# Query product per unit of two token tiles in the mixing stage, with a new order of its prologue

**Profile.** One profiled execution on the slowest core, in us unless ns is written; L12 is line 12 of the kernel. 1 busy time (PEld: TensorE's weight loads), 2 busy tenths in 40 slices (PEclk: granted clock), 3 DMA queues, 4 the chain that ended last, 5 costly groups with the idle time before them and its releaser, 6 DMA issues. The chain is left out here.

```text
span 4276.2 us, 51827 instructions
## 1 busy us (share of the span) xinstructions
PE 3736.6 (87%) x19454; PEld 2804.1 (66%) x19454; DVE 2002.8 (47%) x3063; ACT 1547.6 (36%) x2582; POOL 600.3 (14%) x921
## 2 busy tenths in 40 slices
PE   7999976799999784778689967699999999999997
PEld 6777853555656662442478844487887888788775
DVE  4143325777865786322454254534443443443333
ACT  3243423354444444211243242323433432442232
POOL 2001000354556100213121000000000000000000
PEclk9999985899999787867699977899999999999998
DMA  4233221310110213626454114633332333332222
GB/s 149 85 108 123 88 81 34 92 48 22 39 42 21 79 41 130 226 94 185 118 142 131 37 68 167 205 99 103 119 123 94 128 123 96 106 120 88 73 85 72
DMA packets 266349, 425.86 MB, mean 100 GB/s; under 512 B 48755, under 2 KB 154594, under 8 KB 264642
## 3 DMA queue, kind: packets, MB, share of 16 engines
q1 hardware_dynamic: 221430, 297.26, 21.9%
q0 software_dynamic: 35424, 119.86, 9.3%
q10 hardware_dynamic: 9248, 5.46, 0.5%
HBM read 337.99 MB, written 86.60 MB: 99 GB/s over the span
## 5 line engine op out<-in xcount | busy, mean ns | idle before, releaser
L2900 DVE TENSOR_TENSOR ff_wl<-ff_w_raw,ff_w 128x2048 fp32r<-128x2048 f32 x128 | 293.4, 2292 | 309.5 <-ACT ff_w L2788 308.6
L2692 PE MATMUL ff_p<-ff_h,ff_wl 128*128 128x512 f32 x1024 | 402.6, 393 | 31.5 <-DVE ff_wl L2900 23.5
L2753 PE MATMUL ff_p<-ff_w,ff_yl 128*128 128x512 f32 x1024 | 404.4, 395 | 12.3 <-DVE ff_yl L2910 9.6
L2753 PE MATMUL ff_p<-ff_wl,ff_yh 128*128 128x512 f32 x1024 | 401.4, 392 | 0.0
L2753 PE MATMUL ff_p<-ff_w,ff_yh 128*128 128x512 f32 x1024 | 401.3, 392 | 0.0
L2692 PE MATMUL ff_p<-ff_h,ff_w 128*128 128x512 f32 x1024 | 400.4, 391 | 0.0
L2692 PE MATMUL ff_p<-ff_hl,ff_w 128*128 128x512 f32 x1024 | 400.4, 391 | 0.0
L1617 ACT ACTIVATE att_e<-att_p 128x512 f32<-128x512 f32 (+3 forms) x432 | 205.1, 509 | 308.8 <-PE att_p L1505 305.7
L2788 ACT ACTIVATE ff_w<-ff_w_raw 128x2048 fp32r<-128x2048 f32 x128 | 244.6, 1911 | 150.2 <-PE ff_p L2753 113.0
L1669 DVE TENSOR_REDUCE att_mx<-att_p 128x1 f32<-128x512 f32 (+3 forms) x432 | 230.2, 573 | 84.6 <-PE att_p L1536 59.9
L2910 DVE TENSOR_TENSOR ff_yl<-ff_y,ff_yh 128x512 fp32r<-128x512 f32 x256 | 171.5, 689 | 202.3 <-ACT ff_yh L2802 202.3
(11 more groups left out here) (742 smaller groups left out, 7616.3 us busy)
## 6 DMA issues: line engine op xcount, KB each, us to landing
ff_w_raw<-in_w_ff SPq DMA_DIRECT2D x128, 1024.0 KB, 5.3
att_raw<-scratch_feat SPq DMA_DIRECT2D x72, 256.0 KB, 4.2
scratch_feat<-proj_f SPq DMA_DIRECT2D x68, 256.0 KB, 2.0
smp_fox_kv<-in_cache_fox_kv SPq DMA_DIRECT2D x64, 256.0 KB, 5.4
smp_fox_kv<-in_cache_fox_kv POOLq DMA_DIRECT2D x64, 256.0 KB, 6.0
proj_w_raw<-in_w_in POOLq DMA_DIRECT2D x24, 512.0 KB, 4.3
proj_w_raw<-in_w_in POOLq DMA_DIRECT2D x40, 256.0 KB, 4.0
proj_x<-in_x_prompt POOLq DMA_DIRECT2D x16, 512.0 KB, 4.4
```

The source lines that it names most:

```text
L2692: last = mm(p[:, bank, :], lhs(a, c), b[:, c, :], start=(c == 0 and a is wl), stop=(c == KC - 1 and a is w and b is h))
L2753: last = mm(bank, a[:, v % NY, cols], b[:, U % 2, o:o + 512], start=(q == 0 and s == 0 and a is yl), stop=(q == UB - 1 and s == 3 and a is ...
L2900: v_.tensor_tensor(wl[:, U % 2, :], w_raw[:, U % 2, :], w[:, U % 2, :].bitcast(F32), ALU.subtract).then_inc(w_lo, 1)
```

**Timings so far.**

| what | value |
|---|---|
| median of three runs | 4271.49 us |
| profiled execution's own time | 4277.97 us |
| its span | 4276.2 us, mean granted clock 0.908 |
| PE busy over the span | 3736.6 us (87%) |
| query matmuls, 128 columns (three groups x256) | mean 284 to 286 ns of one |
| their starts in the stage's tail, PEclk near a half | 0.21 us apart, with 128 columns and with 32 |
| PE in 2430 to 2465 us | 27.99 us busy, PEclk 0.62 |
| first query matmul; last instruction that takes a query (start) | 2178.2 us; 2461.4 us |

**Computes.**

```python
def _mix_residual(x, o_a, o_b, o_c, o_d, W, l):
    gm = W['g_mix'][l]
    groups = jnp.concatenate([
        _rms(o_a.reshape(B, L, GROUP_W), gm[:GROUP_W]),
        o_b.astype(x.dtype),
        _rms(o_c.reshape(B, L, GROUP_W), gm[2 * GROUP_W:3 * GROUP_W]),
        _rms(o_d, gm[3 * GROUP_W:])], axis=-1)
    y = groups @ W['w_out'][l]                  # 1024 x 1024
    return x + _rms(y, W['norms'][l, 1])

def _cross_and_ffn(x, xa_kv, W, l):
    h = _rms(x, W['norms'][l, 2])
    q = (h @ W['xa_wq'][l])                     # 1024 x 256
    ...
```

**Modification.** The query product is made once per unit of 256 tokens: `hh`, `hl` and `qT` hold one unit and are no longer double-buffered, and the 48 matmuls have 256 columns on their moving side. Its output moves to the banks of `p_s` that the sums use, with waits to match. In the prologue the first loads change places, the two engines take the splits of the output weights and the recurrence's steps in another order, the query weights are loaded behind the recurrence's stores, and they are split in the loop, beside the first two tiles.

```diff
...
             sh = SampleHgrn(nc, r, home, I, O, S, K, p_y[:, 1, :], p_turn[:])
             w_last = r.sb("w_last", [P, D], home=home)
         tmp, xn = r.sb("tmp", [P, D]), r.sb("xn", [P, 2, D])
-        hh, hl, qT = r.sb("hh", [P, 2, KC, P], F32R), r.sb("hl", [P, 2, KC, P], F32R), r.sb("qT", [P, 2, 2, P])
+        hh, hl, qT = r.sb("hh", [P, KC, UW], F32R), r.sb("hl", [P, KC, UW], F32R), r.sb("qT", [P, 2, UW])
         w_loaded, wq_loaded, c_loaded = r.sems("w_loaded", KC), r.sem("wq_loaded"), r.sem("c_loaded")
         gm_loaded = r.sem("gm_loaded")
         raw_loaded, nsa_loaded, x_loaded = r.pool_sem("raw_loaded"), r.pool_sem("nsa_loaded"), r.pool_sems("x_loaded", XR)
-        x_stored, q_stored = r.sems("x_stored", XR), r.sems("q_stored", 2)
+        x_stored, q_stored = r.sems("x_stored", XR), r.sem("q_stored")
         w_hi, w_lo, q_scaled, q_hi, q_lo = (r.sem(n) for n in ("w_hi", "w_lo", "q_scaled", "q_hi", "q_lo"))
         combined, squared, added, summed, ln_g, rs_done, scaled, y_hi, y_lo = (r.sem(n) for n in (
             "combined", "squared", "added", "summed", "ln_g", "rs_done", "scaled", "y_hi", "y_lo"))
...
                 src = I["x_prompt"][tile(n), :] if n < N - 1 else I["x_sample"]
                 pool.dma_start(x[0:rows(n), n % XR, :], src).then_inc(x_loaded[n % XR], 16)
 
+            load_raw(0)
             load_nsa(0)
-            load_raw(0)
             sh.set_masks(pool)
             load_nsa(1)
             load_x(0)
...
                 sp.dma_start(w_raw[c % 4], I["w_out"][c * P:(c + 1) * P, :]).then_inc(w_loaded[c], 16)
             sp.dma_start(gpost[:], I["norms"][1].partition_broadcast(P)).then_inc(c_loaded, 16)
             sp.dma_start(gnext[:], I["norms"][2].rearrange("(c p) -> p c", p=P), allow_slow_non_contiguous=True).then_inc(c_loaded, 16)
+            sh.store(sp)
             sp.wait_ge(w_lo, 7)
             sp.dma_start(q_raw, I["xa_wq"].rearrange("(c p) n -> p c n", p=P)).then_inc(wq_loaded, 16)
-            sh.store(sp)
-
-            def store_q(n):
-                sp.wait_ge(q_out, n + 1)
-                sp.dma_start(S["xa_q"][:, tile(n)].rearrange("(c p) t -> p c t", p=P), qT[:, n % 2, :, 0:rows(n)]
-                             ).then_inc(q_stored[n % 2], 16)
+
+            def store_q(u):
+                sp.wait_ge(q_out, u + 1)
+                sp.dma_start(S["xa_q"][:, unit(u)].rearrange("(c p) t -> p c t", p=P), qT[:, :, 0:width(u)]).then_inc(q_stored, 16)
 
             for n in range(N):
                 sp.wait_ge(x_done, n + 1)
                 sp.dma_start(S["x1"][tile(n), :], x[0:rows(n), n % XR, :]).then_inc(x_stored[n % XR], 16)
-                if n >= 3:
-                    store_q(n - 3)
-            for n in range(N - 3, N):
-                store_q(n)
+                if n % TU == 0 and n >= 2 * TU:
+                    store_q(n // TU - 2)
+            store_q(NU - 2)
+            store_q(NU - 1)
             for k in range(XR):
                 sp.wait_ge(x_stored[k], 16 * ((N - 1 - k) // XR + 1))
-            for k in range(2):
-                sp.wait_ge(q_stored[k], 16 * ((N - 1 - k) // 2 + 1))
+            sp.wait_ge(q_stored, 16 * NU)
 
         @block.tensor
         def _(pe):
...
                 pe.wait_ge(added, u + 1)
                 if u:
                     pe.wait_ge(ln_g, u)
+                if u >= 3:
+                    pe.wait_ge(q_out, u - 2)
                 for g in range(3):
                     last = mm(p_s[:, g * UW:g * UW + width(u)], K["ones"][:], sq[:, g, 0:width(u)], start=True, stop=True)
                 last.then_inc(summed, 1)
...
                                                K["ident"][0:rows(n), 0:rows(n)])
                 last.then_inc(turned, 1)
 
-            def query(n):
-                pe.wait_ge(h_lo, n + 1)
-                if n == 0:
+            def query(u):
+                pe.wait_ge(h_lo, min(TU * u + 2, N))
+                pe.wait_ge(ln_g, min(u + 3, NU))
+                if u == 0:
                     pe.wait_ge(q_lo, 1)
                 else:
-                    pe.wait_ge(q_out, n)
+                    pe.wait_ge(q_out, u)
                 for g in range(2):
-                    out = p_s[:, 3 * UW + g * P:3 * UW + g * P + rows(n)]
+                    out = p_s[:, g * UW:g * UW + width(u)]
                     for c in range(KC):
                         for k, (weight, part) in enumerate(((qh, hh), (ql, hh), (qh, hl))):
-                            last = mm(out, weight[:, c, g * P:(g + 1) * P], part[:, n % 2, c, 0:rows(n)],
+                            last = mm(out, weight[:, c, g * P:(g + 1) * P], part[:, c, 0:width(u)],
                                       start=(c == 0 and k == 0), stop=(c == KC - 1 and k == 2))
                 last.then_inc(q_mm, 1)
 
...
             sums(0)
             sh.values(pe)
             sh.norm(pe)
-            for i in range(N + 2):
+            for i in range(N + 1):
                 if i < N:
                     product(i)
                 if 1 <= i <= N:
                     turn(i - 1)
-                if i >= 2:
-                    query(i - 2)
+                if i % TU and i > TU:
+                    query(i // TU - 1)
                 if i % TU == 0 and i // TU + 1 < NU:
                     sums(i // TU + 1)
+            query(NU - 1)
 
         @block.scalar
         def _(act):
...
 
             def h_high(n):
                 act.wait_ge(turned, n + 1)
-                if n >= 2:
-                    act.wait_ge(q_mm, n - 1)
+                if n >= TU:
+                    act.wait_ge(q_mm, n // TU)
                 turned_rows = p_turn[:].rearrange("p (c q) -> p c q", c=KC)[:, :, 0:rows(n)]
-                s.activation(hh[:, n % 2, :, 0:rows(n)], turned_rows, ACT.Copy).then_inc(h_hi, 1)
-
-            def take_query(n):
-                act.wait_ge(q_mm, n + 1)
-                if n >= 2:
-                    act.wait_ge(q_stored[n % 2], 16 * (n // 2))
-                s.activation(qT[:, n % 2, :, 0:rows(n)], p_s[:, 3 * UW:].rearrange("p (c q) -> p c q", c=2)[:, :, 0:rows(n)],
+                s.activation(hh[:, :, n % TU * P:n % TU * P + rows(n)], turned_rows, ACT.Copy).then_inc(h_hi, 1)
+
+            def take_query(u):
+                act.wait_ge(q_mm, u + 1)
+                if u:
+                    act.wait_ge(q_stored, 16 * u)
+                s.activation(qT[:, :, 0:width(u)], p_s[:, 0:2 * UW].rearrange("p (c q) -> p c q", c=2)[:, :, 0:width(u)],
                              ACT.Copy, scale=QSCALE).then_inc(q_out, 1)
 
             sh.decays(act)
-            square(0)
             high(0)
             high(1)
+            square(0)
+            high(2)
             root(0)
-            high(2)
             y_high(0)
             high(3)
             sh.root(act)
             for c in range(4, KC):
                 high(c)
-            act.wait_ge(q_scaled, 1)
-            s.activation(qh[:], q_raw, ACT.Copy).then_inc(q_hi, 1)
             act.wait_ge(sh.done, 2)
-            act.wait_ge(sh.stored, 64)
-            for i in range(N + 3):
+            for i in range(N + 2):
                 u = (i + 1) // TU
                 if 1 <= i <= N:
                     first(i - 1)
...
                     h_high(i - 2)
                 if i % TU == 0 and u + 1 < NU:
                     square(u + 1)
-                if i >= 3:
-                    take_query(i - 3)
+                if i % TU == 0 and i > TU and i // TU - 2 < NU:
+                    take_query(i // TU - 2)
                 if 1 <= i <= N:
                     second(i - 1)
                 if i % TU and u < NU:
                     y_high(u)
+                if i == 1:
+                    act.wait_ge(q_scaled, 1)
+                    s.activation(qh[:], q_raw, ACT.Copy).then_inc(q_hi, 1)
+                    act.wait_ge(sh.stored, 64)
+            take_query(NU - 1)
 
         @block.vector
         def _(dve):
...
             def h_low(n):
                 dve.wait_ge(h_hi, n + 1)
                 turned_rows = p_turn[:].rearrange("p (c q) -> p c q", c=KC)[:, :, 0:rows(n)]
-                v.tensor_tensor(hl[:, n % 2, :, 0:rows(n)], turned_rows, hh[:, n % 2, :, 0:rows(n)].bitcast(F32), ALU.subtract
-                                ).then_inc(h_lo, 1)
+                at = slice(n % TU * P, n % TU * P + rows(n))
+                v.tensor_tensor(hl[:, :, at], turned_rows, hh[:, :, at].bitcast(F32), ALU.subtract).then_inc(h_lo, 1)
 
             sh.differences(dve)
+            low(0)
+            sh.factors(dve)
+            low(1)
             combine(0)
-            sh.factors(dve)
+            sh.weigh(dve)
             add(0)
-            low(0)
-            low(1)
-            sh.weigh(dve)
+            low(2)
             scale(0)
-            low(2)
-            sh.gather(dve)
             y_low(0)
             low(3)
+            sh.gather(dve)
+            low(4)
             sh.outputs(dve)
-            for c in range(4, KC):
```

(18 more changed lines are left out.)

**Effect.** Change in run time: -1.2%.

The changed kernel takes 4226.95 us, median of four runs (4217.16 to 4235.58), against 4273.17 us before (4271.3 to 4288.73). The ratio is 0.9876, 95% interval 0.9856 to 0.9895: 1.2% faster, or 0.0124 x 4273 = 53 us. Medians and ratio differ by 7 us because the runs of either kernel spread over 17 to 18 us.

What follows compares the result with a forecast made beforehand. TensorE was taken to bound the mixing stage from the second tile on. Gains of 36 us from the queries and 5 us from the prologue made 41 us, 4271.5 - 41 = 4230 us, 8 times in 10 within 4216 to 4250 us.

Steps and rivals of the forecast that it cites:

- main term: Query matmuls before the last product: seven queries per unit replace fourteen per tile, 34 to 38 us less.
- Two smaller terms: Prologue before the sums of unit 1, 5 us of gain; queries behind the last turn, two as before, no gain counted.
- TensorE bounds the stage from the second tile on: Mixing stage: TensorE busy all the time at full clock, VectorE and ScalarE less than half, so saved issue saves time.
- The prologue gives 5 us, 0 to 10: Before the sums of unit 1, TensorE idles 11.75 us; moving the query weights' split back gains 5 us, 0 to 10.
- The tail brings nothing: Behind the last turn two queries remain, as before; no gain was counted.
- The way to slower: Mixing stage: TensorE waits for norms, clock halves; six tiles cost 68 us, 4298 us; slower by over 0.5%: 0.03.

**Why the prediction was right.**

The forecast was 4230 us, 41 us less than before, within 4216 to 4250 us; measured were 4226.95 us and a gain of 46 us by the medians, 53 us by the ratio. The mechanism was the right one, and its main term came out within the range stated for it. Two smaller terms were too low by 6 us each. That the median still lies well inside the range owes something to luck: the stage itself gained 52 us, which from 4271.5 us makes 4219 us, 3 us above the lower bound.

**The main cause: a query matmul costs nearly the same with 256 moving columns as with 128, because with 128 its weight load paces it, so one query per 256 tokens has little more than half the cost.** Right. The forecast took 0.111 to 0.122 us for a matmul of 256 columns, and 34 to 38 us of gain up to the last product; the traces show 0.120 us against 0.111 us, and 35.1 us less between the sums of unit 1 and the end of the last product. From its first start to the start of what follows, a query takes 5.39 us before and 5.83 us after; fourteen and seven of them make 14 x 5.39 - 7 x 5.83 = 34.6 us. The rest is two small terms that nearly cancel: the sums of unit 1 and the product behind them take 2.0 us less, since they no longer begin at half clock, and a new gap costs 1.5 us.

Two runs show that it is the count of loads. With everything as in the changed kernel but each query made of two halves of 128 columns, the starts were 0.11 us apart again, the part between the sums of unit 1 and the last product took 281.3 us in place of 244.0 us, and the kernel took 4275.53 us against 4278.65 us before (ratio 0.999, 0.998 to 1.0): the prologue's gain was in it, and half as many matmuls again behind the last turn took it back. With the kernel before and 64 instead of 128 weight columns in most query matmuls, the starts were 0.06 us apart at unchanged moving columns (one run, 4232.43 us). The Trainium skill, page "TensorE: Matmul & The Clock Gate", section "LDWEIGHTS (loading the stationary operand)", gives the load as the number of weight columns divided by 1.2, in ns, whatever the rows: 107 ns for 128 columns and 53 ns for 64. The traces agree at full clock, with 111 and 60 ns between starts; at half clock they show 213 and 107 ns, which the figure does not give. Whether load or moving columns set the 0.120 us at 256 is not shown: half of the 0.233 us of a matmul with 512 columns is 0.117 us, as near to it as the load.

**TensorE bounds the stage from the second tile on.** Right: in the steady 204.5 us after the change it is busy for 204.50 us at clock 1.00. The new waits (a single buffer of turned rows, one more condition on the sums) cost nothing there: ScalarE now waits up to 5 us for a query before it copies the next turned rows, but the product behind it lasts 11 us. The one new gap is 1.47 us before the second turn, in the first tiles, where VectorE now also scales and splits the query weights.

**The prologue gives 5 us, 0 to 10.** Too low: the sums of unit 1 start 11.0 us earlier, counted from the start of the stage, and the new prologue alone made the kernel 11 us faster (ratio 0.9974, 0.9962 to 0.9987). The step that failed is "the weights now load behind the stores, and VectorE waits for them before the first tile's post-norm"; the forecast gives no working for the 5 us that it leaves. The issue of the two groups of stores took 5.87 and 3.36 us on the queue before the change, and 1.02 and 0.82 us in its new place. It was over at 2128.75 us, while the load of the query weights also waits for a split of the output weights, which ended at 2130.35 us: the stores did not hold it up at all. The load was issued 57.6 us into the stage, against 54.9 us before, and VectorE waited 0.52 us for it in place of 7.53 us. What makes the sums early is VectorE's order: it prepares unit 1 from 2131.40 us on, directly behind the splits of the output weights, where before it did so from 2145.87 us on, behind the query weights. The whole idle time of 11.75 us went away; the first product starts 1.6 us later in the stage and takes 0.9 us less, as its clock rises earlier (0.83 on average in place of 0.78), which leaves the 11.0 us.

**The tail brings nothing.** The forecast said of the two queries behind the last turn that they remain as before, and put no gain on them. Their count did remain, but the tail fell from 31.5 to 25.3 us. 2.1 us come from ScalarE's order: before, it copied the query of tile 14 ahead of the last tile's second norm, and waited 3.61 us for that query; after, that norm waits only for VectorE, and the last turn starts 6.9 us behind the last product in place of 9.0 us. ScalarE, before the change and then after it:

```profile
2436.14 0.39 ACT L4653 ACTIVATE mix_qT<-mix_p_s 128x256 f32<-128x256 f32 x1 [3.61 <-PE mix_p_s L4574]
2436.42 1.04 ACT L4630 ACTIVATE mix_squares<-mix_x 32x1024 f32<-32x1024 f32 x1
...
2385.91 1.05 ACT L4632 ACTIVATE mix_squares<-mix_x 32x1024 f32<-32x1024 f32 x1 [1.75 <-DVE mix_x L4741]
```

The other 4.1 us are the clock: the last two queries took 17.4 us in place of 21.5 us. The windows of the changed kernel, from the first of these queries to the end:

```profile
core 0: us, PE busy (x) PEld busy (x) DVE busy (x) ACT busy (x) POOL busy (x), PEclk, DMA share, GB/s
...
2389.00:2395.00 6.00, 6.00 (x31) 5.93 (x31) 0.00 (x0) 0.00 (x0) 0.00 (x0) 0.50 0.01 3
2395.00:2400.50 5.50, 4.39 (x38) 4.21 (x37) 0.42 (x1) 0.87 (x2) 0.00 (x0) 1.00 0.13 47
2400.50:2407.00 6.50, 6.30 (x36) 6.19 (x35) 0.00 (x0) 0.16 (x1) 0.00 (x0) 0.60 0.00 1
```

The granted clock rose from 1.2 to 2.4 GHz in the middle of the queries. Before, it stayed at 0.50 for all of them:

```profile
2440.00:2462.00 22.00, 20.83 (x97) 20.56 (x96) 0.42 (x1) 0.99 (x3) 0.00 (x0) 0.50 0.02 7
```

With the query per unit and the old prologue the tail was as in the changed kernel (17.5 us for the last queries, with 0.97 in their middle); with only the prologue changed it was as before (21.4 us, all at 0.50). So the gain came with the query per unit; why the clock rose there, no run isolates.

**The way to slower**, a clock that falls for want of queries between the products, did not come: the clock was 1.00 from the sums of unit 1 to the end of the last product.

Summed, 11.0 + 35.1 + 6.2 = 52.3 us, which is the stage's own difference, and agrees with 53 us by the ratio. The spans of the two traces differ by 8 us more, in stages whose code is the same; what part of that is chance was not tested, and no run isolates it.

**What to carry to other kernels.**

Read the distance between the starts of matmuls, not their duration, and compare it with the distance of shorter and of longer ones: if it does not move with the moving columns, the weight load or another fixed cost paces them, and each load should serve more columns. A run with fewer weight columns tells the two apart. Up to some number of moving columns the added ones are almost free: here 256 took 0.120 us against 0.111 us for 128, with 128 weight columns, while 512 took 0.233 us. When work is moved off a prologue's path, ask for each wait whether it is a cost of the instruction or only the age of what it waits for: a queue entry that took 6 us in one place took 1 us in another.

**What the runs showed of the hardware.**

- With fp32r operands, 128 weight columns and full clock, 128 moving columns take 0.11 us from start to start, 256 take 0.12 us, and 512 take 0.233 us. At half clock it is 0.213 us with 32, with 128 and with 256 columns. With 64 weight columns and 128 moving ones it is 0.06 us at full clock and 0.107 us at half clock.
- TensorE was busy for nearly all of the tail's queries in every kernel, and its clock was not the same. With queries of 128 moving and 128 weight columns it was at 0.50 when they began and stayed there, though TensorE was busy for 20.83 of 22 us before the change, and for 30.89 of 32 us with the query in two halves; the kernel with only the prologue changed shows the same. With queries of 256 moving columns it was also at 0.50 when they began, and rose to full level after 5.6 us of them in the changed kernel and after 3.8 us with the query per unit alone; in both it fell again during the queries of 32 columns. With 64 weight columns and 128 moving ones it was still at 1.00 when the queries began, behind a wait of 2.99 us for the last norms, fell to 0.50 after 1.6 us of them, and was at 1.00 again in the queries of 32 columns. This is one trace of each kernel; what the chip looks at was not tested.
